# The last weights in smaller transfers, and half of the output finished on ScalarE

## What was changed

The last three pairs (6 MB) come as eight transfers: four single blocks of 1 MB and four pieces of 512 KB, each with a semaphore of its own, on which TensorE waits ahead of the chunks that need it. They go into the same double slots and are issued at the same points of TensorE's progress as the pairs. The group sum of down0 is taken by TensorE in the middle of down1 (behind its block 11), that of down1 at the end, both into one accumulation. VectorE multiplies down0 with g_final before the root is known; once it is, ScalarE scales this half and stores it from its own queue, while VectorE does down1 as before and SyncE stores it.

```diff
+TAIL_PAIRS, PIECE = 3, (2, 2, 2, 2, 1, 1, 1, 1)
+PIECE_FROM = [sum(PIECE[:i]) for i in range(len(PIECE))]
 # SyncE
-            for u in range(U):
-                sp.wait_ge(S["y_ready"], u + 1)
-                sp.dma_start(out[:, u * COL:(u + 1) * COL], y[:, u, :]).then_inc(S["out_stored"], 16)
+            sp.wait_ge(S["y_ready"], 1)
+            sp.dma_start(out[:, (U - 1) * COL:], y[:, U - 1, :]).then_inc(S["out_stored"], 16)
             sp.wait_ge(S["out_stored"], 16 * U)
 # GpSimd
+            half_rows = wtail.rearrange("n p c -> (n p) c")
+            whole_rows = wlast.rearrange("n p c -> (n p) c")
+            def gather_piece(d, i):
+                first, count = PIECE_FROM[i], PIECE[i]
+                cols = slice(first % 4 * SB // 2, (first % 4 + count) * SB // 2)
+                source, part = (half_rows, first - 8) if count == 1 else (whole_rows, first // 2)
+                nc.gpsimd.indirect_dma_start(
+                    double[d][:, cols], None, source, bass.IndirectOffsetOnAxis(ap=row_index[:, 0:1], axis=0),
+                    element_offset=part * P * count * SB // 2, bounds_check=P - 1, oob_is_err=False).then_inc(
+                        S[f"piece_landed{i}"], 16)
             for m, (d, _, after) in enumerate(PAIR_PLACES):
                 pool.wait_ge(S["block_done"], after)
...
+                if m >= PAIRS - TAIL_PAIRS:
+                    for i in range(len(PIECE)):
+                        if PIECE_FROM[i] // 4 == m - PAIRS + TAIL_PAIRS:
+                            gather_piece(d, i)
+                    continue
 # TensorE, own_block
                 chunks = SB // width
+                first = 2 * (o - len(OWN) + 2 * TAIL_PAIRS)
                 for i in range(chunks):
+                    at_half, within = divmod(2 * i, chunks)
+                    if within == 0 and first + at_half in PIECE_FROM:
+                        pe.wait_ge(S[f"piece_landed{PIECE_FROM.index(first + at_half)}"], 16)
 # TensorE, the end
-            own_unit("down1")
-            pe.wait_ge(S["sumsq_out"], U)
-            sum_over_groups("sum_out", 7, 8)
+            def sum_of_half(u):
+                def go():
+                    pe.wait_ge(S["sumsq_out"], u + 1)
+                    bank = take_tp("sum_out") if u == 0 else tp_bank("sum_out")
+                    end = nc.tensor.matmul(bank[:, 0:1], same_token[:, :], sumsq[:, 7 + u:8 + u], start=u == 0,
+                                           stop=u == U - 1)
+                    if u == U - 1:
+                        end.then_inc(S["tp_ready"], 1)
+                return go
+            own_unit("down1", {UNIT_BLOCKS["down1"] // 2: sum_of_half(0)})
+            sum_of_half(U - 1)()
 # ScalarE, the end
             root(slice(6, 7))
+            act.wait_ge(S["y_gained"], 1)
+            act.wait_ge(S["rs_ready"], 5)
+            nc.scalar.activation(y[:, 0, :], y[:, 0, :], ACT.Copy, scale=rs[:, 6:7]).then_inc(S["y_scaled"], 1)
+            act.wait_ge(S["y_scaled"], 1)
+            act.dma_start(out[:, 0:COL], y[:, 0, :]).then_inc(S["out_stored"], 16)
 # VectorE, the end
+            dve.wait_ge(S["sumsq_out"], 1)
+            dve.wait_ge(*tp_stored("g_fin0"))
+            nc.vector.tensor_tensor(y[:, 0, :], acc_of("down0")[:, :], g_fin[:, 0, :], ALU.mult).then_inc(
+                S["y_gained"], 1)
...
-            for u in range(U):
-                dve.wait_ge(*tp_stored(f"g_fin{u}"))
-                nc.vector.scalar_tensor_tensor(y[:, u, :], acc_of(f"down{u}")[:, :], rs[:, 6:7], g_fin[:, u, :],
-                                               ALU.mult, ALU.mult).then_inc(S["y_ready"], 1)
+            last = U - 1
+            dve.wait_ge(*tp_stored(f"g_fin{last}"))
+            nc.vector.scalar_tensor_tensor(y[:, last, :], acc_of(f"down{last}")[:, :], rs[:, 6:7], g_fin[:, last, :],
+                                           ALU.mult, ALU.mult).then_inc(S["y_ready"], 1)
```

More of the change, by code:

```diff
@@ L220, in after_unit, with build @@
     return next(s for s in range(STEPS) if last < own_of_step(s).stop) + 1
-def build(nc, wstream, wpairs, x_all, x_rows, own_rows, x_own, rows, consts, params, wsmall, w_gate, w2, out_gains, out):
+def build(nc, wstream, wpairs, wlast, wtail, x_all, x_rows, own_rows, x_own, rows, consts, params, wsmall, w_gate, w2, out_gains, out):
     with ExitStack() as ctx:
@@ L350, in build @@
         tp = banks[6:8]
-        names = """first_landed0 first_landed1 xT_first first_w_hi first_w_lo first_h_hi first_h_lo const_landed rows_landed own_T_landed xT_landed0 xT_landed1 xT_landed2 xT_landed3 own_ready h_lo_ready xres_landed pool_zeroed dve_zeroed act_zeroed par_landed x_landed0 x_landed1 ws_landed gate_landed
+        names = """first_landed0 first_landed1 xT_first first_w_hi first_w_lo first_h_hi first_h_lo const_landed rows_landed own_T_landed xT_landed0 xT_landed1 xT_landed2 xT_landed3 own_ready h_lo_ready xres_landed y_gained y_scaled pool_zeroed dve_zeroed act_zeroed par_landed x_landed0 x_landed1 ws_landed gate_landed
             masks_landed gla_mask_landed gains_landed w2_landed out_stored
@@ L361, in build @@
         S = {n: ctx.enter_context(nc.semaphore(n)) for n in names + [f"landed{s}" for s in range(SLOTS + EARLY + LATE)] + [
-            f"pair_landed{d}" for d in range(DOUBLE_SLOTS)]}
+            f"pair_landed{d}" for d in range(DOUBLE_SLOTS)] + [f"piece_landed{i}" for i in range(len(PIECE))]}
         block = ctx.enter_context(nc.Block())
@@ L524, in next_block @@
                 half = (n - SINGLES) % 2
+                if n >= len(ORDER) - 2 * TAIL_PAIRS:
+                    return double[d][:, half * SB:(half + 1) * SB]
                 pe.wait_ge(S[f"pair_landed{d}"], 16 * (held + 1))
@@ L1752 @@
     out_gains = np.concatenate([out_gains, takes.reshape(U * J + 1, -1)], axis=1)
+    pairs = stream[SINGLES:].reshape(PAIRS, 2, P, SB).transpose(0, 2, 1, 3).reshape(PAIRS, P, 2 * SB)
     shared = {
         "wstream": stream[:SINGLES],
-        "wpairs": stream[SINGLES:].reshape(PAIRS, 2, P, SB).transpose(0, 2, 1, 3).reshape(PAIRS, P, 2 * SB),
+        "wpairs": pairs[:-TAIL_PAIRS],
+        "wlast": stream[-2 * TAIL_PAIRS:-2],
+        "wtail": stream[-2:].reshape(2, P, 2, -1).transpose(0, 2, 1, 3).reshape(4, P, -1),
         "params": params,
```

## What the kernel has to compute

```python
x = x + merged @ w_out[l]
h = rms_norm(x, g_ffn[l])
x = x + (silu(h @ w_ffn_gate[l]) * (h @ w_ffn_up[l])) @ w_ffn_down[l]   # 5632 -> 2048
return rms_norm(x, g_final)          # x * rsqrt(mean(x*x) + eps) * g_final
```

## Baseline

| what | us |
|---|---|
| time, median of 3 (lowest) | 837.12 (836.67) |
| profiled execution: time | 836.93 |
| profiled execution: span of the slowest core (7) | 835.1 |
| spans of the working cores 1, 3, 5 | 832.8, 831.2, 832.1 |
| PE busy | 763.3 (91%) |
| DMA rate, mean | 397 GB/s |
| DMA in the chain that ended last | 32% |

### Its profile

The page is one execution under the profiler, slowest core; times in us unless marked ns, Lnnn a source line. Parts: engine busy times, 40 slices in busy tenths (PEclk is TensorE's granted clock), DMA queues, the critical chain, the costliest instruction groups (busy, mean ns, idle before and its releaser), DMA issues.

```text
span 835.1 us, 9544 instructions; the slowest of 8 cores (764.1 to 835.1 us)
## 1 busy us (share of the span) xinstructions
PE 763.3 (91%) x4156; PEld 394.0 (47%) x4156; DVE 201.1 (24%) x309; ACT 144.9 (17%) x214; POOL 244.2 (29%) x236
## 2 busy tenths in 40 slices
PE   6999999999999999999999999999777777877875
PEld 4966756766766665656344433332222223322221
DVE  5653663322253132331333120100000000000001
ACT  5521442121111122321232100200000000000000
POOL 6733343433234333442311122222211121121000
PEclk9999999999999999999999999999999999999999
DMA  8999999988869999999999999999999999999994
GB/s 294 399 400 425 389 376 388 401 331 325 349 256 374 392 361 382 407 426 426 412 431 432 427 430 433 430 428 431 432 428 433 430 428 434 428 430 429 428 432 177
DMA packets 34900, 331.29 MB, mean 397 GB/s; under 512 B 4133, under 2 KB 4389, under 8 KB 6314
## 3 DMA queue, kind: packets, MB, share of 16 engines
q0 software_dynamic: 31824, 321.93, 93.3%
q1 hardware_dynamic: 2602, 7.64, 2.5%
q10 hardware_dynamic: 432, 1.10, 0.5%
HBM read 330.13 MB, written 0.52 MB: 396 GB/s over the span
## 4 chain that ended last, share of the span: by engine, by line
PE 65%; DMA 32%; DVE 1%; issue 1%; ACT 1%; DVEq 0%; POOLq 0%; SPq 0%; ACTq 0%
PE bank L601 34%; DMA double<-wpairs,row_index 30%; PE bank L644 16%; PE bank L636 5%; PE bank L748 2%; PE bank L659 2%; DMA ring<-wstream,row_index 1%; PE bank L786 1%; PE bank L811 1%; DMA row_index<-rows 1%; PE bank L545 1%; PE bank L796 1%; PE bank L734 0%; DVE ring_lo L1347 0%; PE bank L808 0%
## 5 line engine op out<-in xcount | busy, mean ns | idle before, releaser
L485 POOL DMA_INDIRECT ring<-wstream,row_index x135 | 145.5, 1078 | 229.5 <-PE bank L644 123.3
L601 PE MATMUL bank<-double,f_T 128*64 128x512 f32 (+1 forms) x768 | 159.5, 561 | 32.0 <-DMA double<-wpairs,row_index 32.0
L507 POOL DMA_INDIRECT double<-wpairs,row_index x86 | 85.1, 989 | 306.3 <-PE bank L601 239.9
L601 PE MATMUL bank<-ring,h_own_T 128*64 128x512 f32 x576 | 128.7, 596 | 0.0
L601 PEld LDWEIGHTS bank<-double,f_T 128*64 128x64 f32 x768 | 53.9, 136 | 133.0 <-issue 89.8
L1347 DVE TENSOR_TENSOR ring_lo<-ring,w_hi 128x1024 fp32r<-128x1024 f32 x63 | 76.9, 1225 | 153.2 <-ACT w_hi L1019 151.6
L644 PE MATMUL bank<-h_hi,w_hi 128*128 128x256 f32 x376 | 109.7, 292 | 3.3 <-DVE ring_lo L1347 2.6
L644 PE MATMUL bank<-h_lo,w_hi 128*128 128x256 f32 x376 | 107.1, 285 | 0.0
L644 PE MATMUL bank<-h_hi,ring_lo 128*128 128x256 f32 x376 | 106.9, 284 | 0.0
L1019 ACT ACTIVATE w_hi<-ring 128x1024 fp32r<-128x1024 f32 x62 | 65.6, 1060 | 232.8 <-PE bank L644 183.3
L601 PE MATMUL bank<-double,act_T 128*64 128x512 f32 x352 | 82.1, 609 | 23.3 <-DMA double<-wpairs,row_index 23.2
(11 more groups left out here) (194 smaller groups left out, 572.9 us busy)
## 6 DMA issues: line engine op xcount, KB each, us to landing
ring<-wstream,row_index POOLq DMA_INDIRECT x135, 9.8
h_tok<-x_all SPq DMA_DIRECT2D x2, 1024.0 KB, 13.5
x_T<-x_rows SPq DMA_DIRECT2D x3, 512.0 KB, 11.7
double<-wpairs,row_index POOLq DMA_INDIRECT x86, 41.3
ring<-wstream ACTq DMA_DIRECT2D x2, 512.0 KB, 8.7
x_T<-x_rows SPq DMA_DIRECT2D x2, 256.0 KB, 8.4
h_own_T<-own_rows SPq DMA_DIRECT2D x1, 512.0 KB, 9.4
ws<-wsmall SPq DMA_DIRECT2D x1, 512.0 KB, 14.9
```

The source lines that it names most:

```text
L485: nc.gpsimd.indirect_dma_start(ring[PLACES[n][0]][:, :], None, stream_rows, bass.IndirectOffsetOnAxis(ap=row_index[:, 0:1], axis=0), eleme ...
L507: nc.gpsimd.indirect_dma_start(double[d][:, :], None, pair_rows, bass.IndirectOffsetOnAxis(ap=row_index[:, 0:1], axis=0), element_offset=m ...
L601: end = nc.tensor.matmul(acc_of(name)[j * T:(j + 1) * T, 0:width], stationary(name, k, j), w[:, i * width:(i + 1) * width], start=k == 0 a ...
```

## Expected

The prediction took the kernel, where changed, as bound by its weight stream; gains of 2.6, 0.3 and 0.5 us (3.4) less 0.2 allowed for transfers gave 837.1 - 3.2 = 833.9 us, range 832.4 to 836.0.

## On the chip

New time over old: 0.9967, so close to no change.

The changed kernel takes 834.51 us (lowest 833.76) against 837.11 us (lowest 836.19) for the kernel before, timed side by side; the ratio is 0.9967 with a 95% interval of 0.9953 to 0.9981. That is 2.6 us less, where 3.2 us were forecast, and the time lies in the range; the interval of the ratio alone would allow 1.6 to 3.9 us. Two of the eight executions of each kernel ran in a slower state, with a lower granted TensorE clock on some cores (0.92 to 0.96 in those of the changed kernel); the two medians include them, the ratio and its interval do not. The profiled execution took 833.76 us; its slowest core (7 again) has a span of 832.0 us, and cores 1, 3 and 5 have 830.3, 831.7 and 831.1 us.

What follows compares the result with a forecast made beforehand.

Steps and rivals of the forecast that it cites:

- Weight stream sets the pace, and the last byte comes at the same time: End of the weight stream: TensorE waits 1.2 us per pair; the last byte still lands at about 824.8 us.
- 0.2 us aside for more and smaller transfers: Last weight transfers: allowance of 0.2 us against the gain for five more transfers and rows of 4 KB, not 16 KB.
- 12 of 16 matmuls leave the end: 2.6 us: Behind the last landing: four matmuls left instead of 16, about 1.0 us in place of 3.68, so 2.6 us less.
- TensorE doesn't fall behind: TensorE on the last pieces: they land every 1.2 us and need 0.9 us each, so it keeps up.
- The group sum of the first half moves into down1's waits: 0.3 us: Sum over the groups: one matmul instead of two at the end, down0's half summed during weight waits, 0.3 us less.
- Both halves multiplied at once and stored from two queues: 0.5 us: Final multiplications and stores: VectorE and ScalarE each take one half, the last store leaves about 0.7 us earlier, counted as 0.5.
- The feared loss from small packets, about 4.5 us: Last 6 MB: small packets and eight completions slow it from 14.5 to 19 us, leaving 838.5 us, still within 2%.

## Afterwards

### Why the forecast held, and which term of it missed

The main cause of the 2.6 us is the smaller last transfers. Before, a pair of 2 MB landed last, and all its 16 matmuls, 3.68 us, ran behind that; now 512 KB land last and four matmuls, 1.10 us, follow. With the transfers changed alone and the old end of the kernel, the time fell by the same share as with the whole change (ratio to the kernel before 0.9966, interval 0.9952 to 0.9979, against 0.9967, 0.9953 to 0.9981), and the stretch from the last landing to the end fell from 10.3 to 7.7 us. With the end of the kernel changed alone the time could not be told from that of the kernel before (ratio 0.9994, 0.9985 to 1.0003), and the stretch was 10.1 us.

- **Weight stream sets the pace, and the last byte comes at the same time.** Right: it came at 824.44 us against 824.82 on the slowest core. The forecast set 0.2 us aside for more and smaller transfers; there the last 6 MB took 14.76 us against 14.59. On all four working cores it is 14.75 to 14.76 us now; with whole pairs (the kernel before, and the kernel with only its end changed) it is 14.58 to 14.76 us on seven of eight and 15.24 on one, so the cost is 0.2 us or less.
- **12 of 16 matmuls leave the end: 2.6 us.** Right, 3.68 - 1.10 = 2.58 us (the trace counts two matmuls for each chunk of 128 x 512). The forecast said that TensorE doesn't fall behind, since a piece lands every 1.2 us and takes 0.9 us. That holds only if TensorE has caught up when the pieces begin, which the single blocks ahead of them see to. With whole pairs up to the last one, and only that one in pieces, TensorE ran 32 matmuls without a gap behind the last whole pair (7.09 us), ended 1.0 us later than with the change, and the ratio to the kernel before was 0.9978 (0.9967 to 0.9988). The forecast had the right number but did not name this condition, so that it was met is luck as far as the forecast goes.
- **The group sum of the first half moves into down1's waits: 0.3 us.** Right in kind, a little large: the sum in the chain went from 0.62 to 0.40 us.
- **Both halves multiplied at once and stored from two queues: 0.5 us.** This is the step that failed: it gave nothing. The forecast read the end from the last store's issue, which it put 0.7 us earlier, and took off only 0.2 us for both transferring at once and for ScalarE's wait for its own result. The last issue did come 0.6 us earlier behind the root (0.85 in place of 1.46 us). But the two stores are 512 KB, which the DMA engines move in 1.4 to 1.5 us at some 370 GB/s, and in the old kernel the second store was issued 0.7 us after the first, just in time to follow it without a gap. The end is the first store's issue plus 3.1 to 3.2 us in both kernels, and the first store leaves no sooner, as it waits for the same root and the same first multiplication (0.75 us). Issued together, the stores land in 2.5 and 2.7 us in place of 2.1. With ScalarE's store left out, the other lands in 2.1 us and the end comes 0.7 us sooner; with both stores from SyncE's queue the end stays (7.5 to 7.6 us behind the last landing of weights, as with two queues). The Trainium skill, in "DMA: Bandwidth & Descriptors", section "Issuing engines are not separate DMA queues", says that transfers started by different engines share the same 16 DMA engines and that issuing from several saves only the time to issue. The traces agree: from two queues the second store was issued 0.04 us behind the first, from one queue 0.40 us behind it, and the end came 7.5 to 7.6 us behind the last landing of weights either way.

In the stretch behind the last landing the forecast had 3.4 us and the traces show 2.7: the term that missed is 0.5 us of the difference, the group sum 0.1, and the very end, which grew by 0.1 us from the last multiplication on, the rest. The times themselves, 2.6 us less in place of 3.2, can't show this, as the interval of the ratio spans 1.6 to 3.9 us. The range was wider than this miss. The feared loss from small packets, about 4.5 us, showed up as 0.2 us at most.

### What to carry to other kernels

In a kernel bound by a stream of weights, what counts at the end is the work that the last transfer sets off: make that transfer small, and make the ones ahead of it smaller by steps, so that the engine is caught up when the small ones come. How many of the transfers ahead have to be smaller was tried only with two pairs split (enough) and none (too few). Before two final stores are put on two engines, look at what the DMA engines move in the last microseconds: if the transfer is already unbroken, a second queue gains nothing. Leaving a whole store out shortened the end by 0.7 us, half the rows of each store did not; an earlier first store was not tried.

### What the runs showed that was not expected

- Rows of 4 KB in the last 2 MB and of 8 KB in the 4 MB ahead of them, in place of 16 KB, with five more completions, cost only 0.2 us or less over 6 MB (14.76 against 14.59 us on the slowest core).
- GpSimd issued the last four pieces one behind the other, starting them at 780.11 to 783.88 us, where it had issued the one pair at 779.73. The last piece was thus issued 4 us later than the pair and cost nothing by it: it landed 40.5 us behind its issue (824.4 us), the pair 45.0 us behind its own (824.8 us).
- Two stores from 64 rows each (128 KB each) moved at about 200 GB/s, took 0.53 us to issue and landed in 2.4 and 2.9 us, where two from 128 rows (256 KB each) moved at some 370 GB/s, took 0.35 us to issue and landed in 2.5 and 2.7 us. Half of the rows saved no time at all, and the DMA engines were busy for 80% or more of most slices of 0.1 us in that transfer. Why the rate halves was not tried.
- Of the 2.1 us from issue to landing of a lone store of 256 KB from 128 rows, about 0.8 us passed before the first byte moved, 0.8 us was transfer, and some 0.5 us passed between the last byte and the landing.
